# Second block: values of two heads in one bank, channel sums on GpSimd, and rings of four gate tiles in both blocks

### Which function is being tuned?

```
# first block, after attention y_a and spatial gating y_b
merged = sigmoid(ga) * (y_a @ p_a) + sigmoid(gb) * (y_b @ p_b)
x = x + g1 * (merged @ w_o)

# second block: h @ w_in gives a_val, a_gate, q, k, v, f_logit, g_a, g_b
z = a_val * sigmoid(a_gate)
z = depthwise causal convolution over time, 31 taps, 1024 channels, + conv_b
mu = mean(z over channels); var = mean((z - mu)**2 over channels)
z = silu((z - mu) * rsqrt(var + EPS) * ln_g + ln_b);  ya = z @ w_conv_out
# 16 heads of 64: query blocks i = 0..3 of 128 rows, keys up to the diagonal
s = q_i k^T / 8 + c_i - c_k, masked; p = softmax(s); o = p @ v;  yb = o @ w_fox_out
x = x + (sigmoid(g_a) * ya + sigmoid(g_b) * yb) @ w_out
```

### Which lines change?

- **Values of two heads.** The fifth slot of an even head does nothing. That of an odd head does both heads: for each of four key blocks two matmuls of 64 columns each, one into partitions 0 to 63 of bank 6 and one into 64 to 127, at column positions 0 and 64 of the array. One copy of 128 partitions moves both to `Y`. `P` keeps only what lies under the diagonal, and `PT` holds an even and an odd head in two interleaved triangles.
- **Turns in two banks.** Blocks with even i are turned in bank 7, those with odd i in bank 6, and turn n waits for copy n - 2.
- **Channel sums on GpSimd.** GpSimd adds the eight convolution tiles into one (`zsum`, seven additions of 128 x 512, each as soon as its tile is there), and one matmul with `ones` follows in tick 110. It does the same with the squares (`qsum`, seven additions), and one matmul follows in tick 118. The squares have four tiles (`sq` and `hf`). The root, the inverse, the scaling and the silu are one tick later.
- **Rings of four.** Gate tiles go round four places in both blocks. In the first block the third and the fourth are `kT` and `vN`, which are free by then. In the second, GpSimd loads gates 0 to 3, does its seven additions of squares, and loads the rest.

```
 def pe_conv(pe, m, tick):
-    if tick in MEAN_AT:
-        for k in (MEAN_AT[tick] - 1, MEAN_AT[tick]):
-            pe.wait_ge("conv", k)
-            pe.inc(t.matmul(m.PS[:, 7, :], m.ones[:, :], m.zo[:, k, :], start=(k == 0), stop=(k == 7)), "cmean", k)
-    for k in two_at(tick, NORM_AT + 3):
-        pe.wait_ge("csq", k)
-        pe.inc(t.matmul(m.PS[:, 7, :], m.ones[:, :], m.sq[:, k % 2, :], start=(k == 0), stop=(k == 7)), "cvar", k)
+    for which, (name, at) in enumerate((("cmean", max(MEAN_AT)), ("cvar", NORM_AT + 7))):
+        if tick == at:
+            pe.wait_ge("pt2", 62)
+            pe.wait_ge(("zsum", "qsum")[which], 7)
+            pe.inc(t.matmul(m.PS[:, 7, :], m.ones[:, :], m.ht[:, which, :], start=True, stop=True), name)
...
 def pe_heads(pe, m, tick):
...
-            if i:
-                pe.wait_ge("pt2", n - 1)
-            elif h:
+            if n > 1:
+                pe.wait_ge("pt2", n - 2)
+            else:
+                pe.wait_ge("rstd", 2)
+            if i == 1 and h and h % 2 == 0:
                 pe.wait_ge("yhead", h - 1)
...
-        else:
+        elif h % 2:
             pe.wait_ge("pt2", 4 * h + 3)
...
             for c2 in range(NT):
-                ins = t.matmul(m.PS[:, 6, 128 * c2:T], m.vN2[:, c2, c:c + 128], m.PT[:, c2, 128 * c2:T],
-                               start=(c2 == 0), stop=(c2 == NT - 1), skip_group_check=True)
+                for p0 in (0, 64):
+                    ins = t.matmul(m.PS[p0:p0 + 64, 6, 128 * c2:T], m.vN2[:, c2, c + p0:c + p0 + 64],
+                                   head_keys(m, h - 1 + p0 // 64, c2),
+                                   start=(c2 == 0), stop=(c2 == NT - 1), tile_position=(0, p0),
+                                   skip_group_check=True)
             pe.inc(ins, "pv", h)
...
 def act_conv(a, m, tick):
...
     for k in two_at(tick, NORM_AT + 2):
         a.wait_ge("centred", k)
-        if k > 1:
-            a.wait_ge("cvar", k - 2)
-        a.inc(s.activation(m.sq[:, k % 2, :], m.zo[:, k, :], ACT.Square), "csq", k)
+        if k > 3:
+            a.wait_ge("qsum", max(k - 4, 1))
+        elif k > 1:
+            a.wait_ge(f"spill{k % 2}", 32 + k)
+        a.inc(s.activation(square_tile(m, k), m.zo[:, k, :], ACT.Square), "csq", k)
...
+def pool_sum(g, m, which, ks):
+    dst, name = m.ht[:, which, :], ("zsum", "qsum")[which]
+    for k in ks:
+        g.wait_ge(("conv", "csq")[which], k)
+        if k == 0:
+            continue
+        if k > 1:
+            g.own()
+        src = square_tile(m, k) if which else m.zo[:, k, :]
+        before = dst if k > 1 else square_tile(m, 0) if which else m.zo[:, 0, :]
+        g.inc(g.e.tensor_tensor(dst, before, src, ALU.add), name, k)
...
 def pool_second(g, m):
...
+    g.wait_ge("c_out")
+    pool_sum(g, m, 0, range(8))
     g.mark("heads_done")
     g.wait_all("heads_done")
     for c in range(16):
-        if c > 1:
-            g.wait_ge("mix_free", c - 2)
+        if c == 4:
+            pool_sum(g, m, 1, range(8))
+        if c > 3:
+            g.wait_ge("mix_free", c - 4)
...
```

More of the change, by code:

```diff
@@ L230 @@
     "conv_p": "forget cmean cvar",
+    "conv_g": "zsum qsum",
     "heads_p": "qk pturn pv h5turn keyed",
@@ L234 @@
     "in1": "bt1 gl1 mix_in1 row1",
-    "in2": "row2",
-    "in3": "row3",
+    "in2": "gl2 mix_in2 row2",
+    "in3": "gl3 mix_in3 row3",
     "out0": "gate_out0 hrow_out0",
@@ L1001, in pe_conv, with head_rows, head_turned, head_keys @@
     t = pe.e
-    if tick in MEAN_AT:
-        for k in (MEAN_AT[tick] - 1, MEAN_AT[tick]):
-            pe.wait_ge("conv", k)
-            pe.inc(t.matmul(m.PS[:, 7, :], m.ones[:, :], m.zo[:, k, :], start=(k == 0), stop=(k == 7)), "cmean", k)
-    for k in two_at(tick, NORM_AT + 3):
-        pe.wait_ge("csq", k)
-        pe.inc(t.matmul(m.PS[:, 7, :], m.ones[:, :], m.sq[:, k % 2, :], start=(k == 0), stop=(k == 7)), "cvar", k)
+    for which, (name, at) in enumerate((("cmean", max(MEAN_AT)), ("cvar", NORM_AT + 7))):
[3 more added lines that the diff above has]
+            pe.inc(t.matmul(m.PS[:, 7, :], m.ones[:, :], m.ht[:, which, :], start=True, stop=True), name)
+def head_rows(m, i):
+    return m.P[:, 64 * i * (i + 1):64 * (i + 1) * (i + 2)]
+def head_turned(m, h, i):
+    first, stride = (1920 - 640 * i, 768) if h % 2 else (128 * (i + 1), 640)
+    return bass.AP(m.PT, first, [[2560, 128], [stride, i + 1], [1, 128]])
+def head_keys(m, h, c2):
+    first = 1920 - 640 * c2 if h % 2 else 768 * c2 + 128
+    return m.PT[:, first:first + 128 * (4 - c2)]
 def pe_heads(pe, m, tick):
@@ L1018, in pe_heads @@
             pe.wait_ge("prob", n)
-            if i:
-                pe.wait_ge("pt2", n - 1)
-            elif h:
+            if n > 1:
[3 more added lines that the diff above has]
+            if i == 1 and h and h % 2 == 0:
                 pe.wait_ge("yhead", h - 1)
-            for c2 in range(i + 1):
-                ins = t.transpose(m.PS[:, 6, 128 * c2:128 * c2 + 128], m.P[:, i, 128 * c2:128 * c2 + 128],
+            for k in range(i + 1):
+                c2 = i - k if h % 2 else k
+                ins = t.transpose(m.PS[:, 7 - i % 2, 128 * k:128 * k + 128], head_rows(m, i)[:, 128 * c2:128 * c2 + 128],
                                   m.ident[:, :])
             pe.inc(ins, "pturn", n)
-        else:
+        elif h % 2:
             pe.wait_ge("pt2", 4 * h + 3)
-            if h == 8:
+            if h == 9:
                 pe.wait_ge("v_in")
@@ L1598, in act_conv @@
         a.wait_ge("centred", k)
-        if k > 1:
-            a.wait_ge("cvar", k - 2)
-        a.inc(s.activation(m.sq[:, k % 2, :], m.zo[:, k, :], ACT.Square), "csq", k)
-    if tick == NORM_AT + 7:
-        a.wait_ge("cvar", 7)
+        if k > 3:
[3 more added lines that the diff above has]
+        a.inc(s.activation(square_tile(m, k), m.zo[:, k, :], ACT.Square), "csq", k)
+    if tick == NORM_AT + 8:
+        a.wait_ge("cvar")
         a.wait_ge("centred", 7)
         a.inc(s.activation(m.mu[:, :], m.PS[:, 7, :], ACT.Sqrt, bias=m.epst[:, 0:1], scale=1.0 / D), "cdev")
-    for k in two_at(tick, NORM_AT + 10):
+    for k in two_at(tick, NORM_AT + 11):
         a.wait_ge("scaled", k)
@@ L1639, in act_heads @@
                 a.wait_ge("pturn", n - 4)
-            a.inc(s.activation(m.P[:, i, 0:w], m.PS[:, 4 + n % 2, 0:w], ACT.Exp, bias=m.s1[:, i:i + 1],
+            a.inc(s.activation(head_rows(m, i), m.PS[:, 4 + n % 2, 0:w], ACT.Exp, bias=m.s1[:, i:i + 1],
                                accum_out=m.s2[:, i:i + 1]), "exp", n)
@@ L1643, in act_heads @@
             a.wait_ge("inv", n)
-            a.inc(s.activation(m.P[:, i, 0:w], m.P[:, i, 0:w], ACT.Copy, scale=m.s2[:, i:i + 1]), "prob", n)
+            a.inc(s.activation(head_rows(m, i), head_rows(m, i), ACT.Copy, scale=m.s2[:, i:i + 1]), "prob", n)
         if lag == 3 and i < NT:
             a.wait_ge("pturn", n)
-            a.inc(s.activation(m.PT[:, 0:i + 1, 128 * i:128 * i + 128],
-                               m.PS[:, 6, 0:w].rearrange("p (c q) -> p c q", q=128), ACT.Copy), "pt2", n)
-        if lag == 3 and i == NT:
-            p0 = 64 * (h % 2)
+            a.inc(s.activation(head_turned(m, h, i),
+                               m.PS[:, 7 - i % 2, 0:w].rearrange("p (c q) -> p c q", q=128), ACT.Copy), "pt2", n)
+        if lag == 3 and i == NT and h % 2:
             a.wait_ge("pv", h)
-            a.inc(s.activation(m.Y[h // 2][p0:p0 + 64, :], m.PS[p0:p0 + 64, 6, :], ACT.Copy), "yhead", h)
+            a.inc(s.activation(m.Y[h // 2], m.PS[:, 6, :], ACT.Copy), "yhead", h)
             if h == 7:
@@ L2452, in dve_conv @@
         v.inc(e.tensor_tensor(m.zo[:, k, :], m.zo[:, k, :], m.mu[:, :], ALU.subtract), "centred", k)
-    if tick == NORM_AT + 8:
+    if tick == NORM_AT + 9:
         v.wait_ge("cdev")
         v.inc(e.reciprocal(m.mu[:, :], m.mu[:, :]), "cinv")
-    for k in two_at(tick, NORM_AT + 9):
+    for k in two_at(tick, NORM_AT + 10):
         v.wait_ge("csq", k)
```

31 lines of the change are left out of this document (17 added, 14 removed).

### What did one profiled run look like?

One profiled execution on the slowest core, in us unless ns is written; L12 is line 12 of the kernel. 1 busy time (PEld: TensorE's weight loads), 2 busy tenths in 40 slices (PEclk: granted clock), 3 DMA queues, 4 the chain that ended last, 5 costly groups with the idle time before them and its releaser, 6 DMA issues.

```text
span 2931.7 us, 37152 instructions
## 1 busy us (share of the span) xinstructions
PE 2807.8 (96%) x13571; PEld 2351.8 (80%) x13571; DVE 2234.8 (76%) x3019; ACT 1466.8 (50%) x1964; POOL 597.6 (20%) x487
## 2 busy tenths in 40 slices
PE   6989869999999999999999999999999999999998
PEld 4767748888888767776777789999999988888887
DVE  7576548888888762987954699999777658888886
ACT  4343238888888643544542433566666533333332
POOL 0320111111111000000000000233433324444442
PEclk7999989999999999999999999999999999999999
DMA  8764439999999732332333224788999999999995
GB/s 315 231 199 157 159 124 336 369 371 368 356 359 362 284 101 101 116 116 71 110 133 137 88 92 172 253 296 313 351 320 320 320 334 360 361 358 361 360 365 172
DMA packets 201723, 738.01 MB, mean 252 GB/s; under 512 B 24352, under 2 KB 77728, under 8 KB 144960
## 3 DMA queue, kind: packets, MB, share of 16 engines
q1 hardware_dynamic: 124656, 497.12, 47.2%
q0 software_dynamic: 55008, 170.98, 16.6%
q10 hardware_dynamic: 21872, 67.48, 5.9%
HBM read 666.61 MB, written 94.04 MB: 259 GB/s over the span
## 4 chain that ended last, share of the span: by engine, by line
PE 64%; DVE 13%; issue 4%; DMA 3%; ACT 3%; ACTq 0%; DVEq 0%; SPq 0%; POOLq 0%
PE PS L546 56%; DVE wlo L1917 3%; PE PS L1167 2%; PE PS L1033 1%; PE PS L1045 1%; ACT whi L1243 1%; PE PS L867 1%; DVE hf L2722 1%; DVE hf L2734 1%; DVE oh L2708 1%; ACT HH L1887 1%; DMA ht<-in_peer_v_dram,IDX 1%; DMA sq<-in_peer_v_dram,IDX 1%; PE PS L1024 1%; DVE i L2605 0%
## 5 line engine op out<-in xcount | busy, mean ns | idle before, releaser
L1917 DVE TENSOR_TENSOR wlo<-raw,whi 128x2048 fp32r<-128x2048 f32 x392 | 894.3, 2289 | 268.1 <-ACT whi L1243 246.5
L1243 ACT ACTIVATE whi<-raw 128x2048 fp32r<-128x2048 f32 x392 | 751.1, 1917 | 374.0 <-PE PS L546 320.9
L546 PE MATMUL PS<-HH,whi 128*128 128x512 f32 (+1 forms) x2064 | 792.2, 384 | 24.6 <-ACT HH L1279 11.6
L546 PE MATMUL PS<-HH,wlo 128*128 128x512 f32 (+1 forms) x2064 | 755.0, 366 | 0.0
L546 PE MATMUL PS<-HL,whi 128*128 128x512 f32 (+1 forms) x2064 | 754.9, 366 | 0.0
L546 PEld LDWEIGHTS PS<-HH,whi 128*128 128x128 f32 x2064 | 392.1, 190 | 85.7 <-ACT HH L1279 19.8
L546 PEld LDWEIGHTS PS<-HL,whi 128*128 128x128 f32 x2064 | 392.5, 190 | 46.6 <-issue 7.4
L546 PEld LDWEIGHTS PS<-HH,wlo 128*128 128x128 f32 x2064 | 391.3, 190 | 43.6
L546 PE MATMUL PS<-whi,HH 128*128 128x512 f32 x864 | 343.2, 397 | 13.2 <-DVE HL L2766 7.8
L546 PE MATMUL PS<-whi,HL 128*128 128x512 f32 x864 | 339.0, 392 | 0.0
L546 PE MATMUL PS<-wlo,HH 128*128 128x512 f32 x864 | 339.0, 392 | 0.0
(11 more groups left out here) (437 smaller groups left out, 3876.0 us busy)
## 6 DMA issues: line engine op xcount, KB each, us to landing
raw<-in_moe_dram SPq DMA_DIRECT2D x192, 1024.0 KB, 7.4
raw<-in_u_units_dram SPq DMA_DIRECT2D x64, 1024.0 KB, 6.4
raw<-in_v_units_dram SPq DMA_DIRECT2D x64, 1024.0 KB, 8.9
raw<-in_w_in_dram SPq DMA_DIRECT2D x44, 1024.0 KB, 5.2
raw<-in_w_ada_dram SPq DMA_DIRECT2D x24, 1024.0 KB, 6.9
acts_dram<-sS ACTq DMA_DIRECT2D x64, 384.0 KB, 6.0
gates_dram<-XT ACTq DMA_DIRECT2D x24, 1024.0 KB, 8.9
sS<-acts_dram SPq DMA_DIRECT2D x42, 384.0 KB, 7.0
```

Of the source, the lines that this page charges most:

```text
L546: ins = t.matmul(dst, a, b, start=(first and n == 0), stop=(last and n == 2))
L1243: a.inc(a.e.activation(m.whi[p % HRING][:, :, :], m.raw[RAW_SLOT[load_of(p)]][:, :, :], ACT.Copy), "hi", p)
L1917: v.inc(v.e.tensor_tensor(m.wlo[h][:, :, :], m.raw[RAW_SLOT[load_of(p)]][:, :, :], m.whi[h][:, :, :].bitcast(F32), ALU.subtract), "lo_v", p)
```

### How long did it take before?

| what | value |
| --- | --- |
| median of 3 runs (lowest to highest) | 2929.21 us (2927.12 to 2929.61) |
| the profiled execution, its own time | 2933.48 us |
| its span in the profile | 2931.7 us |
| granted TensorE clock, mean | 0.98 |
| second block's ticks in the profile | from 1048 us to 1624 us |
| first block's gated sums | from 282 us to 342 us |

### What did the forecast say?

PE, busy 96% of the span, was taken as the bound, with DVE nearly full in the convolution. Terms 11.0 + 1.6 + 3.1 + 1.2 + 2.7 + 6.4 + 9.2 = 35.2 us gave a median of 2894.0, range 2882 to 2911.

### Faster or slower?

The edit saved 0.97% of the run time.

The changed kernel takes 2900.36 us (median of 4 runs, 2897.98 to 2903.0), the kernel before 2928.16 us beside it (2926.28 to 2929.61). The ratio is 0.9903, with a 95% interval of 0.9892 to 0.9915: 27.8 us faster, and 6.4 us over the forecast of 2894. So the two profiles differ by 35.5 us and the medians by 27.8 (27.8 + 2.4 + 5.3 = 35.5). Whoever takes the first for the gain reads almost 8 us too much.

A forecast was written before the change was run, and what follows sets the result against it.

The forecast's parts named there:

- The ring of the first block: First block's gated sums: four gate tiles remove PE's waits and restore its clock, 11.0 us, bounds 6 and 12.1.
- The rival that they swallow it: Experts' stage: bound by loads that don't start earlier, so the first block's 11.0 us are lost, 2905; chance 0.12.
- The pair of values: Values of two heads: sixteen records in about 2.7 us instead of 4.32, giving 1.6 us a pair, 13 for eight.
- the 1.6 us: Gain of PE time from one pair of heads; also the term on PE's path before the convolution starts.
- the growth of 0.5: Odd heads' slot: does both heads' values and so grows by 0.5 us, while the even head's values go.
- The rival of values in sequence: Values: fp32 halves don't overlap, a pair costs 4.32 us or more, total 2902; chance 0.14.
- The convolution stretches: Both stretches and the time between: 3.1, 1.2 and 2.7 us gained, limited by DVE's free time, GpSimd's additions charged.
- 2 to 5 us shorter each: Sign expected in the profile after: each convolution stretch shorter by this much, with DVE above 95% in them.
- The ring of the second block: Second block's gated sums: PE's four waits of 6.9 us go and 2.3 of clock return, 9.2, bounds 5 and 10.3.
- the term of 6.0 us: End of the convolution: squares' matmuls fall from 6.9 to 0.86 us on PE's path; main part of the 6.4 there.
- The estimate of 0.95 us: One GpSimd addition of 128 x 512, bounds 0.7 and 1.9; also charged to DVE for each addition inside a stretch.
- A sign of being wrong: Convolution: a longer DVE convolution instruction beside GpSimd's additions would show the forecast wrong; no size given.

The follow-up runs named there:

- the second comparison: The unaltered changed kernel measured again, on one chip beside the kernel with rings and pairs but no GpSimd additions: 2898.29 against 2925.53 us, ratio 0.9907.

### Why was the prediction right, and where it was not?

**The ring of the first block** (11.0) measured 11.3 in the profile and 8.6 to 10 in its own run. PE's waits and DVE's for gate tiles are gone and the clock rose to 1.00, as worked out. The range of its own run, 6 to 14 us, is too wide to tell 8 from 11, but the fourteen profiles are 11.3 us apart at the end of the block, with the ring and without.

**The experts pass the gain on.** At the last `XT` of the first block the changed kernel is 11.3 us ahead, at the `x3` behind the experts 11.2 (1020.5 for 1031.7). The fourteen profiles have 11.4 there. The rival that they swallow it has fallen.

**The pair of values** was priced at 2.7 us and takes 2.38, against 4.32 for two heads. That the halves overlap is shown by the kernel with its loops exchanged: 3.93 us. The 2.7, and with it the 1.6 us and the growth of 0.5 that the sum takes from it, was my estimate, and no run shows it: measured are 0.22 us over the 2.16 of full overlap, so that a pair gives 1.9 us and grows by 0.2. The rival of values in sequence has fallen for this order of records, and would have been right for the other. Alternating records ran at 1.8 times the pace of two heads (2.38 for 4.32 us), records of one half after the other at only 1.1 times (3.93).

**The convolution stretches** (3.1 + 1.2 + 2.7 = 7.0) measured 8.6, but not where they were forecast: 1.7, 3.9 and 2.9 us, and in a second profile -0.1, 2.4 and 2.9. "2 to 5 us shorter each" holds for the second stretch alone. Their ceiling was DVE's free time, and DVE became the bound, as the windows show. What the prediction had mixed is who pays: it counted the matmuls of the mean sum among the gains. Without any addition on GpSimd the stretches are as short (A 269.6 and 272.0, against 270.1 and 273.4), and pairs alone give 6.6 of the 8.6.

**The ring of the second block** (9.2): rings alone shortened B by 2.8 (1.8 against the kernel with the first ring alone) and C by 5.2, and 1.6 us follow up to the last `XT`, there as in the changed kernel: together 8.6 to 9.6.

**The step that failed** is the term of 6.0 us, "all on PE's path". It stood on "DVE's subtractions as their pace; GpSimd's seven additions from 1483 end about 1491", and looked for the damage in one place only, at PE's question for `qsum`. That wait never came: the additions took 12.8 us instead of 8 (1458.4 to 1471.2), but ended before PE came to ask. But the same instructions of GpSimd held up DVE, whose subtractions and splits are of the kind that the earlier trace rows showed at 1522 instead of 692 ns. I had charged 0.95 us for each addition inside the stretches and nothing for the seven at their end, where DVE's next splits are what PE multiplies. There each of the seven held up one of them, 7.6 us in all with the split `wlo`, and this gave back the saving: PE waited 1.75 and 4.11 us and its clock fell to 0.91 between 1440 and 1480. B says so in numbers: rings alone 82.1, after 81.8, where 6.4 less was forecast; squares back on PE 79.8. The term is 0.3 instead of 6.4, give or take the 1.5 us to which B is known. That is most of the 7.4 us by which the gain in medians, 27.8, stays behind the 35.2.

**The estimate of 0.95 us** for an addition was too low: it takes 1.26 to 1.31 where no DVE instruction holds it up, and in the changed kernel up to 1.80 behind one. As a price for DVE it was right by luck. DVE's instruction mostly starts 0.24 to 0.40 us behind the addition, waits for its end and takes 0.55 us more, so that it loses 1.0 to 1.1 us. But the prediction charged this price for three additions in the stretches and for none at the squares, while all seven of these met an instruction. A sign of being wrong that it had named, a longer convolution instruction of DVE, did come: three of the `tensor_scalar` took 1.51 to 1.52 us.

In the traces, whichever of an addition and a DVE instruction with two SBUF inputs starts second ends behind the other: in the changed kernel DVE's 0.55 us behind the addition (the longer `wlo` 2.15), the addition 1.12 to 1.16 us behind DVE's. DVE's instructions on a PSUM tile kept their 0.27 to 0.30 us. Held up as well were the three `tensor_scalar`, whose inputs are one tile and columns; they ended 0.28 to 0.29 us behind the addition. I had found the row that spoke against the change and applied it to the stretches alone.

**The total.** The forecast of 35.2 us agrees with the 35.5 between the two profiles, and that is chance. The 6.1 us missing at the squares are made up by 0.3 in the first block, 1.3 ahead of the convolution, 1.6 in it, 0.4 at the second ring and 2.8 behind, most of them smaller than what one execution differs from another. In medians the change gave 27.8 us and, in the second comparison, 27.2. Where the two profiled executions part from their medians isn't shown.

### What carries over to other kernels?

A sum moved to GpSimd is not free because GpSimd is idle: charge VectorE for each addition with SBUF inputs beside which one of its own instructions with two SBUF inputs can start (1.0 to 1.1 us here), above all where VectorE's next instruction is what TensorE waits for, and compare it with leaving the matmuls where VectorE is the bound anyway. TensorE's waits for data also lowered its clock behind them (0.80 and 0.93 in windows that have 1.00 without them), so a deeper ring can be worth more than its waits (11.3 us at the end of the first block, for 8.7 us of waits). Not every wait does this: in the kernel with the squares on both engines PE waited 2.60 us and the clock was 1.00 between 1440 and 1480. Feed two halves of the array in turns, matmul by matmul: a pair took 2.38 us so, and 3.93 with one half after the other.

### What did the runs show that I had not expected?

- GpSimd's additions and DVE's instructions with two SBUF inputs take turns in these traces. Of the 14 additions in the changed kernel 10 met one, or a `tensor_scalar`, that started beside them, and cost DVE 10.5 us together; the other four met none and cost nothing. The average price of an addition says only how often the two meet.
- The 240 `scalar_tensor_tensor` seemed exempt (752 ns at most) only because none started beside one of the 14. With 48 more additions 24 did, and 23 took up to 1784 ns.
- The order of sixteen fp32 records on two halves of the array makes 2.38 or 3.93 us of the same work.
- Eight matmuls for the mean and eight for the squares, moved off PE, were worth nothing between them: the kernel with rings and pairs alone has 0.9893 and 0.99 of the time before, the changed one 0.9903 and 0.9907.
